# Summing the experts' results in memory: scatter with addition in place of eight stored rows a token

### Which function is being tuned?

```python
def moe_ffn(t, router_w, router_bias, w1, w3, w2, sw1, sw3, sw2):
    scores = sigmoid(t @ router_w)
    _, idx = top_k(scores + router_bias, 8)              # 64 experts, 8 per token
    gate = take_along_axis(scores, idx, axis=1)
    gate = 2.5 * gate / sum(gate, -1, keepdims=True)
    # tokens sorted by expert, in blocks of one expert each:
    for tok, g, e in blocks:
        xb = t[tok]
        hb = silu(xb @ w1[e]) * (xb @ w3[e])             # hidden width 256
        acc = acc.at[tok].add((hb @ w2[e]) * g[:, None])
    shared = (silu(t @ sw1) * (t @ sw3)) @ sw2
    return acc + shared
# then: h = layer_norm(ALPHA * h + gate_of_the_condition * moe_ffn(v), ln_w, ln_b)
```

### What was edited?

The gate of an assignment is now laid out by its place in a block, beside the token's number, and VectorE multiplies a block's result by it in the pass that copies it out of PSUM. The scatter is one with addition, into one of two arrays of one row per token; the blocks take turns between the two, and each scatter waits until the one before it in the same array has landed. The arrays of both layers are zeroed in a stage of the first layer's mixer. The residual stage reads two rows a token, TensorE adds both into PSUM with the identity, and the layer norm's passes are arranged in another way, with fewer of them. In the routing stage the gates are made by VectorE ahead of the ranks, ScalarE multiplies the marks of the slots by them, and the matmuls that make the lists have 128 columns in place of 64. Two of the shared expert's four tiles (first layer) move from the blocks stage to the residual stage.

```diff
@@ hgrn_stage (first layer's mixer)
+                pool.memset(zeros, 0.0).then_inc(zeros_made, 1)
...
+                for sums in g.sums[0] + g.sums[1]:
+                    sums = sums.rearrange("(p r) (h d) -> p (r h) d", p=P, h=2)
+                    sp.dma_start(sums, zeros.unsqueeze(1).broadcast_to(sums.shape)).then_inc(sums_zeroed, 16)
+                sp.wait_ge(sums_zeroed, 2 * SUMS * 16)
@@ expert_residual_stage
             def _(sp):
...
+                for n in range(nt):
+                    for a in range(SUMS):
+                        sp.dma_start(came[:, n, a], rows[a][n]).then_inc(fetched[n], 16)
...
             def _(pe):
                 for n in range(nt):
...
+                    if n + DOWN_IN_BLOCKS < nt:
+                        shared_down(g, r, pe, sh_down, n + DOWN_IN_BLOCKS)
+                    pe.wait_ge(fetched[n], 16 * SUMS)
+                    for half in range(2):
+                        for a in range(SUMS):
+                            last = nc.tensor.matmul(g.bank[2 * n + half][:], g.ident, came[:, n, a, half * 512:(half + 1) * 512],
+                                                    start=False, stop=a == SUMS - 1)
+                        last.then_inc(sums_added, 1)
...
             def _(dve):
...
+                for n, i in enumerate(tiles):
+                    v, zz = 1 if i < 2 else 0, z[:, n % 2]
                     for half in range(2):
                         cols = slice(half * 512, (half + 1) * 512)
-                        link(nc.vector.tensor_tensor(zz[:, cols], zz[:, cols], g.bank[2 * n + half][:], ALU.add))
-                    link(nc.vector.tensor_tensor(zz, zz, g.mod_row[:, v], ALU.mult))
+                        dve.wait_ge(sums_added, 2 * n + half + 1)
+                        link(nc.vector.tensor_tensor(zz[:, cols], g.bank[2 * n + half][:], g.mod_row[:, v, cols], ALU.mult))
                     link(nc.vector.scalar_tensor_tensor(zz, g.h[:, i], ALPHA, zz, ALU.mult, ALU.add))
...
+                    link(nc.vector.scalar_tensor_tensor(zz, zz, mv[:, n, 0:1], ln[:, 0], ALU.subtract, ALU.mult))
                     dve.wait_ge(rooted, n + 1)
                     link(nc.vector.reciprocal(mv[:, n, 2:3], mv[:, n, 3:4]))
...
+                    link(nc.vector.scalar_tensor_tensor(g.h[:, i], zz, mv[:, n, 2:3], ln[:, 1], ALU.mult, ALU.add))
@@ routing_stage
+                for n in range(nt):
+                    link(nc.vector.tensor_tensor(prod, onehot[:, n], sig[:, n].unsqueeze(1).broadcast_to([P, TOPK, EXPERTS]), ALU.mult))
+                    link(nc.vector.tensor_reduce(gates[:, n], prod, AX.X, ALU.add))
...
                     for k in range(TOPK):
-                        last = nc.tensor.matmul(g.bank[4][0:SB, 0:NB], in_slot[:, n % 2, k], in_block[:, n % 2, k],
+                        last = nc.tensor.matmul(g.bank[4][:, 0:NB], listed_as[:, n % 2, k].rearrange("p w c -> p (w c)"), in_block[:, n % 2, k],
...
+                for n in range(nt):
+                    act.wait_ge(step, marks["slot", n])
+                    for k in range(TOPK):
+                        nc.scalar.activation(weight_in_slot[:, n % 2, k], in_slot[:, n % 2, k], ACT.Copy, scale=gates[:, n, k:k + 1]).then_inc(weighed, 1)
@@ blocks_stage
-                def scatter(b, q):
+                def scatter(b, p, q, first=False):
                     pool.wait_ge(scatter_listed, b + 1)
                     pool.wait_ge(y_ready, b + 1)
+                    if not first:
+                        pool.wait_ge(stored[(q - SUMS) % DEPTH], 16 * (p + 1) if q >= SUMS else 16 * p)
...
-                    pool.indirect_dma_start(y_halves, bass.IndirectOffsetOnAxis(ap=sidx[q][:], axis=0), y[:, q], None,
-                                            bounds_check=2 * TOPK * n_tok - 1, oob_is_err=False).then_inc(stored[q], 16)
+                    pool.indirect_dma_start(sum_halves[q % SUMS], bass.IndirectOffsetOnAxis(ap=sidx[q][:], axis=0), y[:, q], None, compute_op=ALU.add,
+                                            bounds_check=2 * n_tok - 1, oob_is_err=False).then_inc(stored[q], 16)
...
-                    nc.vector.tensor_copy(y[:, q], g.bank[3][:]).then_inc(y_ready, 1)
+                    nc.vector.tensor_scalar(y[:, q], g.bank[3][:], r["place_gate"][:, bass.ds(b, 1)], None, ALU.mult).then_inc(y_ready, 1)
```

More of the change, by code:

```diff
@@ L83, in shape_tables @@
     slots, half = np.arange(P)[:, None], SB // 2
-    spread = np.concatenate([slots == i % half, slots == half + i % half, slots == i % SB], axis=1).astype(np.float32)
-    places = np.stack([i // (P // 4), 2 * NO_ROW + i // SB], axis=1).astype(np.float32)
+    spread = np.concatenate([slots == i % half, slots == half + i % half, slots == i % SB, slots == SB + i % SB], axis=1).astype(np.float32)
+    places = np.stack([i // (P // 4), i // SB], axis=1).astype(np.float32)
     base = np.concatenate([ident, upper, lower, upper * same, lower * same, chunk_of, iota,
@@ L1082, in state @@
             return st[h][:, chunk % SR]
+        zeros = ctx.enter_context(nc.sbuf_tensor("zeros", [P, 512], F32))[:]
+        zeros_made, sums_zeroed = (new_sem(g, x) for x in ("zeros_made", "sums_zeroed"))
         with nc.Block() as block:
@@ L1092, in _ @@
                 prefetch.start(sp)
+                sp.wait_ge(zeros_made, 1)
+                for sums in g.sums[0] + g.sums[1]:
+                    sums = sums.rearrange("(p r) (h d) -> p (r h) d", p=P, h=2)
+                    sp.dma_start(sums, zeros.unsqueeze(1).broadcast_to(sums.shape)).then_inc(sums_zeroed, 16)
+                sp.wait_ge(sums_zeroed, 2 * SUMS * 16)
             @block.tensor
@@ L1381, in _ @@
                     nc.scalar.activation(tile, g.bank[n][:], ACT.Copy).then_inc(row_copied, 1)
-ROW_RING = 13
-SH_DOWN_AT = ROW_RING * 2 * D
+SUMS = 2
+SH_DOWN_AT = 26 * D
+DOWN_IN_BLOCKS = 2
 def shared_down(g, r, pe, sh_down, n):
@@ L1394, in shared_down, with expert_residual_stage @@
     return last
-def expert_residual_stage(g, l, tiles, r, y_dram):
+def expert_residual_stage(g, l, tiles, r, sums):
     nc = g.nc
     nt = len(tiles)
[L1402 to L1409, removed]
-    room = r["w"][:].rearrange("p s c -> p (s c)")
[L1411 to L1415, removed]
+    (ln_loaded, step, rooted, sums_added) = (new_sem(g, x) for x in ("ln_loaded", "ln_step", "ln_root", "sums_added"))
+    fetched = [new_sem(g, f"sums_fetched{n}") for n in range(nt)]
+    rows = [x.rearrange("(n p) d -> n p d", p=P) for x in sums]
+    room = r["w"][:].rearrange("p s c -> p (s c)")
+    came = room[:, 0:nt * SUMS * D].rearrange("p (n a d) -> p n a d", n=nt, a=SUMS)
+    sh_down, rest = room[:, SH_DOWN_AT:SH_DOWN_AT + 2 * D], room[:, nt * SUMS * D:]
+    ln, z = (rest[:, 2 * i * D:2 * (i + 1) * D].rearrange("p (a d) -> p a d", a=2) for i in range(2))
     with ExitStack() as ctx:
@@ L1419, in expert_residual_stage @@
         marks = {}
-        def piece(n, k):
-            u = n * PAIRS + k // 2
-            return u % RING, 16 * (u // RING + 1)
         with nc.Block() as block:
@@ L1427, in _ @@
             def _(sp):
[L1428 to L1436, removed]
+                for n in range(nt):
+                    for a in range(SUMS):
+                        sp.dma_start(came[:, n, a], rows[a][n]).then_inc(fetched[n], 16)
+                    if n == 1:
                         sp.dma_start(ln, g.dram["ln_rows"][l, 1]).then_inc(ln_loaded, 16)
@@ L1477, in gather_up @@
                     marks["var", n] = link.n
-                def scale(n):
+                    if n == 0:
+                        dve.wait_ge(ln_loaded, 16)
+                    link(nc.vector.scalar_tensor_tensor(zz, zz, mv[:, n, 0:1], ln[:, 0], ALU.subtract, ALU.mult))
                     dve.wait_ge(rooted, n + 1)
                     link(nc.vector.reciprocal(mv[:, n, 2:3], mv[:, n, 3:4]))
[L1482 to L1498, removed]
+                    link(nc.vector.scalar_tensor_tensor(g.h[:, i], zz, mv[:, n, 2:3], ln[:, 1], ALU.mult, ALU.add))
             @block.scalar
@@ L1502, in _ @@
                 for n in range(nt):
-                    for k in range(BY_PE):
-                        nc.scalar.activation(diag[:, n * BY_PE + k], g.ident, ACT.Copy, scale=r["gate"][:, n, k:k + 1]).then_inc(diag_made, 1)
-                for n in range(nt):
                     act.wait_ge(step, marks["var", n])
                     nc.scalar.activation(mv[:, n, 3:4], mv[:, n, 2:3], ACT.Sqrt).then_inc(rooted, 1)
-                    act.wait_ge(step, marks["scale", n])
-                    nc.scalar.activation(z[:, n % 2], z[:, n % 2], ACT.Identity, bias=mv[:, n, 3:4], scale=mv[:, n, 2:3]).then_inc(normed, 1)
 SHARED_BANK = 5
@@ L1546, in routing_stage @@
         at = 4 * NT * EXPERTS
-        silu, tokens = spare[:, at:at + n_tok], spare[:, at + T:at + T + 2 * NB].rearrange("p (u b) -> p u b", u=2)
-        listing = spare[0:SB, at + T + 2 * P:at + T + 2 * P + NB]
```

(85 more changed lines are left out.)

### Where does the old version spend its time?

One profiled execution on the slowest core, in us unless ns is written; L12 is line 12 of the kernel. 1 busy time (PEld: TensorE's weight loads), 2 busy tenths in 40 slices (PEclk: granted clock), 3 DMA queues, 4 the chain that ended last, 5 costly groups with the idle time before them and its releaser, 6 DMA issues. The chain is left out here.

```text
span 2209.3 us, 31786 instructions
## 1 busy us (share of the span) xinstructions
PE 1911.2 (87%) x10720; PEld 978.4 (44%) x10721; DVE 850.5 (38%) x1790; ACT 286.9 (13%) x564; POOL 653.0 (30%) x948
## 2 busy tenths in 40 slices
PE   5999998986899889999998588598689888987785
PEld 2334444744455445555554243245355444543342
DVE  0224468845533223333331827453443222222224
ACT  2123454212000000000001110111100000000001
POOL 1000000000456546666661000000056444544430
PEclk8999999997899999999999899799789999999998
DMA  8665411032499999889994570313469999999964
GB/s 347 242 240 223 184 39 66 22 152 94 159 376 411 412 415 396 314 326 412 386 412 191 243 285 30 152 38 132 200 244 409 413 413 413 397 412 413 414 269 199
DMA packets 99718, 601.66 MB, mean 272 GB/s; under 512 B 23120, under 2 KB 23227, under 8 KB 40188
## 3 DMA queue, kind: packets, MB, share of 16 engines
q1 hardware_dynamic: 64396, 499.67, 56.0%
q0 software_dynamic: 35248, 100.98, 12.3%
HBM read 590.50 MB, written 51.92 MB: 291 GB/s over the span
## 5 line engine op out<-in xcount | busy, mean ns | idle before, releaser
L1845 PE MATMUL bank<-moe_w,blk_xT 128*64 128x256 f32 x5632 | 680.4, 397 | 0.0
L1845 PEld LDWEIGHTS bank<-moe_w,blk_xT 128*64 128x64 f32 x5632 | 404.6, 142 | 218.3 <-issue 30.8
L1856 PE MATMUL bank<-moe_w,xt 128*64 128x512 f32 x1408 | 332.1, 592 | 1.5 <-DVE xt L1942 1.5
L1772 POOL DMA_INDIRECT ada_rows<-v_tokens,blk_gidx x264 | 271.7, 1029 | 143.1 <-issue 137.7
L1930 DVE STREAM_TRANSPOSE blk_xT<-ada_rows 128x512 f32<-128x512 f32 x132 | 93.9, 712 | 446.9 <-PE bank L1845 426.9
L496 PE MATMUL bank<-moe_w,xt 128*128 128x512 f32 x544 | 243.3, 604 | 14.5 <-DMA moe_w<-in_odd_w_in 9.9
L1788 POOL DMA_INDIRECT y_rows<-xt,blk_sidx x176 | 179.4, 1019 | 97.3 <-issue 57.4
L1913 ACT ACTIVATE xt<-bank 128x128 f32<-128x128 f32 x174 | 48.3, 278 | 1042.7 <-PE bank L1845 1042.7
L1949 DVE COPY xt<-bank 128x512 f32<-128x512 f32 x176 | 121.8, 692 | 149.3 <-PE bank L1856 149.3
L496 PEld LDWEIGHTS bank<-moe_w,xt 128*128 128x128 f32 x544 | 103.1, 193 | 147.6 <-issue 135.7
L1856 PEld LDWEIGHTS bank<-moe_w,xt 128*64 128x64 f32 x1408 | 101.1, 137 | 127.4 <-issue 100.4
(11 more groups left out here) (409 smaller groups left out, 1573.9 us busy)
## 6 DMA issues: line engine op xcount, KB each, us to landing
moe_w<-in_experts SPq DMA_DIRECT2D x128, 3072.0 KB, 32.7
moe_w<-in_ada_w POOLq DMA_DIRECT2D x20, 2048.0 KB, 8.1
moe_w<-y_rows SPq DMA_DIRECT2D x24, 1024.0 KB, 17.9
moe_w<-in_even_w_in SPq DMA_DIRECT2D x8, 2048.0 KB, 8.8
moe_w<-in_odd_w_in SPq DMA_DIRECT2D x7, 2048.0 KB, 12.6
moe_w<-in_ada_w SPq DMA_DIRECT2D x4, 2048.0 KB, 14.4
ada_rows<-v_tokens,blk_gidx POOLq DMA_INDIRECT x264
moe_w<-in_even_w_out SPq DMA_DIRECT2D x1, 4096.0 KB, 13.6
```

Of the source, the lines that this page charges most:

```text
L1772: pool.indirect_dma_start(came[q][:, u], None, v_quarters, bass.IndirectOffsetOnAxis(ap=gidx[q][:, u:u + 1], axis=0), bounds_check=4 * n_t ...
L1845: last = nc.tensor.matmul(g.bank[1][64 * h:64 * h + 64, 0:HID], xT[:, k], w[:, s, (2 * k + h) * HID:(2 * k + h + 1) * HID], start=k == 0, ...
L1856: last = nc.tensor.matmul(g.bank[3][64 * h:64 * h + 64, :], hT[:, 64 * m:64 * m + 64], w[:, s, at:at + 512], start=m == 0, stop=m == 1)
```

### How long did it take before?

| | us |
|---|---|
| time, median of 3 | 2213.12 |
| time of the profiled execution | 2211.13 |
| span of the profiled execution | 2209.3 |
| PE busy | 1911.2 |
| DVE busy | 850.5 |
| POOL busy | 653.0 |
| ACT busy | 286.9 |
| HBM read, written | 590.50 MB, 51.92 MB |

### What was predicted before the run?

Bounds: TensorE and DMA engines in first-layer blocks, DMA in second-layer blocks, row fetch then VectorE in residual stages. 48 us saved less 45 added gave 3 us faster, shaded to 2203 us; range 2168 to 2250 us.

### Faster or slower?

The kernel now needs 1.0% more time.

The kernel became slower: 2236.43 us, the median of 4 runs (2233.39 to 2238.55), against 2213.92 us before (median of 4 runs). The ratio is 1.0101, with a 95% interval of 1.0084 to 1.0119. The profiled execution has a span of 2235.5 us, 26.2 us more than the one before.

A forecast was written before the change was run, and what follows sets the result against it.

The forecast's parts named there:

- the DMA term: Blocks of both layers: the adding scatter costs one more read of 25 MB, 41 and 20 us, counted as 35 us.
- the slack of the first layer's later half: First layer's blocks: DMA engines at 0.90 later on, hiding about half of the 41 us added there.
- the last scatters of each layer: End of each layer's blocks: the last two scatters stand in line, costing 2 us.
- The lean to the good side: Blocks: added DMA time may partly lie under TensorE's work, so 2203 us rather than 3 us faster; chance of faster 0.57.
- The residual stages: Residual stages: fewer rows and VectorE passes, 65 to 36 us and 46 to 27 us, together 48 us saved.
- Routing and what is ahead of it: Routing: gates ahead of the ranks and ScalarE's weighing, less the reduction, add about 8 us for both layers.
- The zeroing: Zeroing the arrays falls into a stage with idle engines and costs nothing.
- The chain of waits: Blocks: each scatter waits for the one two blocks before; 6.9 us landing against 13 us, mostly hidden.
- the strongest way to a slower kernel: Blocks: adding scatters land after over 13 us, the chain of two sets the pace, about 2260 us; slower overall 0.33.

### Why the prediction missed the direction

- **The main cause.** The change made the kernel slower because a scatter with addition takes the DMA engines more than twice the time of a plain one, in stages where those engines are full or nearly so with the experts' weights. The indirect queue moved the same 101 MB, but took 353 us of the sixteen engines in place of 272, its gathers included, and the two blocks stages grew by 29.7 and 26.3 us. With the addition alone taken out the kernel took 2182.87 us, 53.6 less. With the plain scatter and bulk copies put in that nobody waits for, 78 us of the engines' time, it took 2232.89 us, which brings back 50.0 of the 53.6 us. With the expert loads cut to a third in both kernels, so that the engines had room, the blocks stages were equal within 1.5 us and the change was a gain of 35.2 us.

- **The step that failed: the size of the DMA term.** The prediction reckoned that the addition costs one more read of the 25 MB that are scattered, 61 us of the engines at 409 GB/s (41 in the first layer, 20 in the second), and that the slack of the first layer's later half hides about half of its part; 35 us were counted, though by these terms it would be about 40. The engines' added time was about 81 us. By the trace's packet records, the first layer's scatters went from 42 us of sixteen engines (what is left of its 4 KB packets beside the gathers, 165 ns each) to 96 us (8192 packets of 2 KB, 187 ns each), 2.3 times as much, and the second layer's from 21 to 48 us. In the second layer, where the engines are full, the added 27 us stand against 26.3 us in the stage; in the first, of 54 us added, 29.7 reached the time, so that 24 were hidden, somewhat more than the 20 expected. So the way in was right and the hiding nearly so; the cost in engine time was set too low, and the blocks grew by 56.0 us, against 37 counted (35, and 2 for the last scatters of each layer).

- The Trainium skill, "Collectives: The Full Stack", section "The bandwidth ceiling: the fold count and why AG ≠ RS ≠ AR", says of ring collectives that the one that reduces goes at about half the rate of the one that only copies, because the add needs two source reads and both go through the same ring. This case's trace is of that order, 2.3 times the engine time for the same bytes, though for scattered half rows and not for a collective.

- **The lean to the good side.** The prediction's sum was 3 us of gain, and it then went to a gain of about 10 us, since the added DMA time might lie under TensorE's work. Nothing in the rows bore that out for the second layer: in its full stretch TensorE already worked only 165 of 200 us, and was the one that waited. In the first layer the hiding had been counted already. The chance of 0.57 for faster leaned on it.

- **The residual stages: right, a little large.** Expected were 29 and 19 us saved; 25.8 and 16.6 were measured. VectorE's passes for a tile fell to 7.4 us, as reckoned, but its first pass starts 8.5 us after the stage does, not 6, and the matmuls of one shared tile now stand at the stage's start.

- **Routing and what is ahead of it.** About 8 us were expected for both routing stages, and they grew by 3.5 and 4.0 us. The zeroing cost nothing that shows: the stage that holds it took 52.6 us (429.8 - 377.2 before, 432.4 - 379.8 after) in both. The stretch up to the first routing and the second layer's mixer grew by 2.7 and 2.4 us, which nothing in the prediction allowed for, and which no run here traced to a cause. With the expert loads cut the first stretch was 543.0 us without the change and 539.1 with it, so its growth may be no more than how executions vary.

- **The chain of waits: mostly hidden, as said.** The forecast named late landing that paces the blocks as the strongest way to a slower kernel, at 2260 us. A slower kernel came, but by another way. The prediction reckoned with the old landing of 6.9 us; it went to 10.6 us in the median in the first layer, which the 12 us of two blocks mostly cover. With four arrays in place of two the kernel took 2230.46 us, and with each scatter sent one block sooner 2231.35 us, against 2236.43, so the waits hold some 5 us of it; the same few us may stand behind both. The Trainium skill, "DMA: Bandwidth & Descriptors", section "Rules for kernel authors", asks for such a wait between accumulating DMAs to the same bytes, as additions are lost without it. No run here shows that, since none left the wait out where rows are shared.

- **What stays open.** The trace does not tell how the engines carry out the addition. Its packets are of 2 KB in place of 4 KB, but plain packets of 2 KB in the direct queue, all of them outside the blocks stages, took 89 ns in the same trace, against 187 for one that adds, so their size alone would hardly double the cost; no run tested this. In the second layer the kernel with the plain scatter still took 539.4 us for its blocks against 532.7 before, on another routing. Its last weights had come after 516.7 us, against 518.2 before: the difference lies behind them, in the last blocks (22.7 us against 14.5), and why these took longer no run shows.

### What carries over to other kernels?

Price a DMA by the engines' time and not by its bytes, and look at whether the engines are full where it runs: an addition in memory moved work from a stage of 65 us, where it had cost time, into a stage where each further microsecond of engine time cost two thirds of one. A long wait in the profile (180 us on one engine) is not shown to be a cause until it has been taken away: here nearly three quarters of it went, and 5 us came back. To test for contention, give the engines room in both kernels, and then put the same engine time back in another form.

### What did the runs show of the hardware?

- An indirect scatter with addition took 1.62 us of GpSimd for each instruction against 1.02 us for a plain one, and GpSimd's small copies of the lists beside it took 0.44 and 0.48 us in place of 0.18; with the addition taken out they were back at 1.02 and 0.18 us:

```profile
L1734 POOL COPY blk_gidx<-moe_gather 128x2 uint32 (+1 forms) x172 | 30.9, 182 | 257.1 <-DVE blk_xT L1899 255.3
```

- The engines' time for an adding packet is not fixed: 187 ns with the engines full, and 237 to 242 ns with the expert loads cut, where they were 0.64 to 0.72 busy. A plain packet of 4 KB took about 166 and 174 ns.
- Under the full load a scatter with addition landed after 10.6 us in the median of the first layer and a plain one after 6.9. With the loads cut, the last packet of one ended about 4.5 and 2.7 us after its issue.
- The counter of bytes read from memory does not show the addition's reading: 571.69 MB with it, 570.64 MB without.
- TensorE's granted clock was 1.00 in all stretches shown in which it was never idle, and 0.93, between its levels of 1.2 and 2.4 GHz in the mean, in the two stretches after the change where it waited most for weights. With the loads cut it was 1.00 there too. The matmuls with the experts' first weights took 382 ns in the mean wherever it was never idle; from 1700 to 1950 us they took 406 ns before the change and 417 after it. So in these traces the wait for weights cost a little twice, as idle time and as slower matmuls.
